# Convolution and memory-key projections in 256-output pieces whose high weight half multiplies both activation halves in one matmul

## The edit

The three convolution layers (c, u, b) become six pieces of 256 outputs and the memory-key layer four, all run by the existing `piece`. `MN` gets the joint layout of both halves that this needs. Of each piece ScalarE copies the second sum (high weight by low activation plus low weight by high activation) from PSUM to SBUF, and VectorE adds the first sum to it (`joined`) and then does the layer's own arithmetic on half-width tiles. The two multiplications by the row scale that the `cc` layer had become one by its square (`rr`) on each half. The convolution taps of each half follow its own `cu` piece. The banks of the gate and branch layers behind are exchanged (0 and 1), which is not shown, and the fetches take the new names.

```diff
-    MN = (at("mn_hi", [P, 8, T], F32R, 144), at("mn_lo", [P, 8, T], F32R, 152))
+    MN = pair("mn", 8, 144)
+    rr = at("rr", [P, T], F32, 180)
...
-    U["cc"], U["cu"], U["cb"] = (cols(w_in, c, 512, 8) for c in (512, 1024, 0))
+    CONV = [f"{name}{g}" for name in ("cc", "cu", "cb") for g in range(2)]
+    for i, name in enumerate(CONV):
+        U[name] = cols(w_in, (512, 1024, 0)[i // 2] + 256 * (i % 2), 256, 8)
...
-    U["mk0"], U["mk1"] = (cols(w_kv, 512 * i, 512, 8) for i in range(2))
+    for i in range(4):
+        U[f"mk{i}"] = cols(w_kv, 256 * i, 256, 8)
...
-        linear("cc", HA, 1, None, a_evac.on("sv"), lambda i: attention(2 + i))
-        linear("cu", HA, 0, None, v_evac.on("sq"), lambda i: attention(4 + i))
-        linear("cb", HA, 1, None, v_evac.on("cc"), lambda i: attention(6 + i))
+        for i, name in enumerate(CONV):
+            free = v_evac.on(CONV[i - 2]) if i >= 2 else (a_evac.on("sv"), v_evac.on("sq"))[i]
+            piece(name, HA, 1 - i % 2, None, free)
+            attention(2 + i)
...
-            free = v_evac.on(("cu", "cb")[g]) if g < 2 else a_stat.on(("gate", g - 2))
+            free = v_evac.on(f"cb{g}") if g < 2 else a_stat.on(("gate", g - 2))
...
-                unit_tm(f"gate{g}", i, HA, g % 2, free if i == 0 else None)
+                unit_tm(f"gate{g}", i, HA, 1 - g % 2, free if i == 0 else None)
...
-        linear("mk0", MN, 2, None, v_evac.on("br12"))
-        linear("mk1", MN, 3, None, v_split.on(("mg", 1)))
+        for i in range(4):
+            piece(f"mk{i}", MN, 2 + i % 2, None, (v_evac.on("br12"), v_split.on(("mg", 1)), v_evac.on("mk0"),
+                                                  v_evac.on("mk1"))[i])
...
-        column_sums("xattn", nsq, 2, v_evac.on("mk0"), v_stat.on(("fold", "xattn")))
+        column_sums("xattn", nsq, 2, v_evac.on("mk2"), v_stat.on(("fold", "xattn")))
...
-        e.wait_ge(*v_evac.on("mk1"))
+        e.wait_ge(*v_stat.on("mk3"))
...
-        for name in ("cc", "cu", "cb"):
-            for u, _, _ in U[name]:
-                hi(u + 2)
-                attention(t)
-                t += 1
-        e.wait_ge(*v_stat.on("conv"))
+        for i, name in enumerate(CONV):
+            hi(U[name][0][0] + 2)
+            e.wait_ge(*whole(name))
+            if i == 0:
+                e.wait_ge(*pe_turn.on("sk"))
+            if i >= 2:
+                e.wait_ge(*v_stat.on(("cc", i - 2) if i < 4 else ("taps", i % 2)))
+            half_sum = (cc if i < 2 else z)[:, 2 * (i % 2):2 * (i % 2) + 2, :]
+            e.activation(half_sum, split_sums(1 - i % 2)[1], ACT.Copy).then_inc(*a_evac.up(name))
+            attention(t)
+            t += 1
+        e.wait_ge(*v_stat.on(("conv", 1)))
...
-        hi(U["mk0"][1][0])
+        hi(U["mk1"][0][0])
...
-        hi(U["mk0"][0][0] + 2)
+
+        def key_half(i):
+            e.wait_ge(*whole(f"mk{i}"))
+            e.activation(xK[:, 2 * i:2 * i + 2, :], split_sums(2 + i % 2)[1], ACT.Copy).then_inc(*a_evac.up(f"mk{i}"))
+
+        hi_for("mk0")
+        key_half(0)
...
-        hi(U["mk0"][1][0] + 2)
...
+        key_half(1)
+        hi_for("mk2")
+        key_half(2)
+        hi_for("mk3")
+        key_half(3)
...
-        lo(U["cc"][0][0] + 2)
-        attention(2)
-        lo(U["cc"][1][0] + 2)
-        attention(3)
-        evac("cc", 1, cc[:, :, :], Rw)
-        e.wait_ge(*v_evac.on("cc"))
-        e.tensor_tensor(cc[:, :, :], cc[:, :, :], rows4(Rw), ALU.mult).then_inc(*v_stat.up("cc"))
-        lo(U["cu"][0][0] + 2)
-        attention(4)
-        lo(U["cu"][1][0] + 2)
-        attention(5)
-        e.wait_ge(*whole("cu"))
-        e.wait_ge(*v_stat.on("cc"))
-        e.tensor_tensor(z[:, :, :], wide(banks[0][:, :]), cc[:, :, :], ALU.mult).then_inc(*v_evac.up("cu"))
-        e.wait_ge(*v_evac.on("cu"))
-        for m in range(4):
+        def joined(name, half_sum, s):
+            e.wait_ge(*a_evac.on(name))
+            e.tensor_tensor(half_sum, split_sums(s)[0], half_sum, ALU.add).then_inc(*v_evac.up(name))
+            e.wait_ge(*v_evac.on(name))
+
+        def taps(m):
...
-                e.scalar_tensor_tensor(out=cc[:, m, s:T], in0=z[:, m, 0:T - s], scalar=wc[i], in1=cc[:, m, s:T],
-                                       op0=ALU.mult, op1=ALU.add).then_inc(*v_stat.up((f"tap {i}", m)))
-                e.wait_ge(*v_stat.on((f"tap {i}", m)))
-        e.wait_ge(s_mk, 16)
-        e.tensor_copy(masks[:, :, :], mk[:, :, :]).then_inc(*v_stat.up("masks"))
-        lo(U["cb"][0][0] + 2)
-        attention(6)
-        lo(U["cb"][1][0] + 2)
-        attention(7)
-        e.wait_ge(*whole("cb"))
-        e.tensor_tensor(cc[:, :, :], wide(banks[1][:, :]), cc[:, :, :], ALU.mult).then_inc(*v_evac.up("cb"))
-        e.wait_ge(*v_evac.on("cb"))
-        e.tensor_tensor(cc[:, :, :], cc[:, :, :], rows4(Rw), ALU.mult).then_inc(*v_stat.up("conv"))
+                mm = e.scalar_tensor_tensor(out=cc[:, m, s:T], in0=z[:, m, 0:T - s], scalar=wc[i], in1=cc[:, m, s:T],
+                                            op0=ALU.mult, op1=ALU.add)
+                if i == 1:
+                    mm.then_inc(*v_stat.up(("tap 1", m)))
+                    e.wait_ge(*v_stat.on(("tap 1", m)))
+                else:
+                    mm.then_inc(*v_stat.up(("tap 0", m) if m % 2 == 0 else ("taps", m // 2)))
+
+        e.wait_ge(*pe_turn.on("sk"))
+        e.tensor_tensor(rr[:, :], Rw[:, :], Rw[:, :], ALU.mult).then_inc(*v_stat.up("r squared"))
+        e.wait_ge(*v_stat.on("r squared"))
+        for i, name in enumerate(CONV):
+            g, s = i % 2, 1 - i % 2
+            r_ = slice(2 * g, 2 * g + 2)
+            c_, z_ = cc[:, r_, :], z[:, r_, :]
+            lo(U[name][0][0] + 2)
+            if i < 2:
+                joined(name, c_, s)
+                e.tensor_tensor(c_, c_, rows4(rr, 2), ALU.mult).then_inc(*v_stat.up(("cc", i)))
+            elif i < 4:
+                joined(name, z_, s)
+                e.wait_ge(*v_stat.on(("cc", g)))
+                e.tensor_tensor(z_, z_, c_, ALU.mult).then_inc(*v_stat.up(("z", g)))
+            else:
+                joined(name, z_, s)
+                e.wait_ge(*v_stat.on(("taps", g)))
+                e.tensor_tensor(c_, z_, c_, ALU.mult).then_inc(*v_stat.up(("gated", g)))
+                e.wait_ge(*v_stat.on(("gated", g)))
+                e.tensor_tensor(c_, c_, rows4(Rw, 2), ALU.mult).then_inc(*v_stat.up(("conv", g)))
+            attention(2 + i)
+            if 2 <= i < 4:
+                e.wait_ge(*v_stat.on(("z", g)))
+                taps(2 * g)
+                taps(2 * g + 1)
+            if i == 3:
+                e.wait_ge(s_mk, 16)
+                e.tensor_copy(masks[:, :, :], mk[:, :, :]).then_inc(*v_stat.up("masks"))
+        e.wait_ge(*v_stat.on(("conv", 1)))
...
-        lo(U["mk0"][1][0])
+        lo(U["mk1"][0][0])
...
+
+        def keys(i):
+            k_ = xK[:, 2 * i:2 * i + 2, :]
+            joined(f"mk{i}", k_, 2 + i % 2)
+            e.tensor_tensor(k_, k_, rows4(Rm, 2), ALU.mult).then_inc(*v_stat.up(f"mk{i}"))
+
...
+        keys(0)
...
-        evac("mk0", 2, xK[:, 0:4, :], Rm)
...
-        evac("mk1", 3, xK[:, 4:8, :], Rm)
+        keys(1)
+        lo_for("mk2")
+        keys(2)
+        lo_for("mk3")
+        keys(3)
...

...
```

More of the change, by code:

```diff
@@ L459, in sync @@
                         bass.AP(scratch, 127 - 16 * g, [[383, 16], [16 * 384, 8], [1, 256]])).then_inc(s_bias, 16)
-        fetch_for("svf", "sq", "cc")
+        fetch_for("svf", "sq", "cc0", "cc1")
         e.dma_start(mk[:, :, :], d["c_masks"].rearrange("p (l n) -> p l n", l=7)).then_inc(s_mk, 16)
-        fetch_for("cu", "cb")
+        fetch_for(*CONV[2:])
         for i in range(6):
@@ L471, in sync @@
             fetch_for_pair(e, fetch, "mo", k)
-        fetch_for("mk0", "mk1", "xq0", "xq1", "mv0", "mv1")
+        fetch_for("mk0", "mk1", "mk2", "mk3", "xq0", "xq1", "mv0", "mv1")
         for k in range(2):
@@ L870, in tensor @@
         e.wait_ge(*v_split.on(("y", 7)))
-        unit_tm("br01", 0, Y, 0, a_stat.on(("gate", 4)), K=4, off=4)
+        unit_tm("br01", 0, Y, 1, a_stat.on(("gate", 4)), K=4, off=4)
         e.wait_ge(*v_split.on(("y", 15)))
-        unit_tm("br02", 0, Y, 1, a_stat.on(("gate", 5)), K=4, off=8)
+        unit_tm("br02", 0, Y, 0, a_stat.on(("gate", 5)), K=4, off=8)
         e.wait_ge(s_x2, 16)
@@ L876, in tensor @@
         turn("x2", x_tm2, 2, 1, v_evac.on("br00"))
-        unit_tm("br10", 0, Y, 0, v_evac.on("br01"), K=4)
+        unit_tm("br10", 0, Y, 1, v_evac.on("br01"), K=4)
         e.wait_ge(*v_stat.on(("merged", 0)))
-        turn("mg", mg, 1, 0, v_evac.on("br02"))
+        turn("mg", mg, 0, 0, v_evac.on("br02"))
         unit_tm("br11", 0, Y, 3, a_evac.on(("x2", 0)), K=4, off=4)
@@ L888, in tensor @@
         both(("mo0", "mo1"), MG, (0, 1), lambda k: v_split.on(("mg", k // 4)),
-             (v_evac.on("br10"), v_split.on(("mg", 0))), turn_merged)
+             (v_split.on(("mg", 0)), v_evac.on("br10")), turn_merged)
         def h_ready(name):
```

(8 more changed lines are left out.)

## The computation

```python
h = rms_norm(x, mix_norm_g[l])                        # x: 256 tokens x 1024
(c_b, c_c, c_u, ...) = split_proj(h @ w_in[l])        # c_*: 512 columns each
z = c_c * c_u
y = conv(z, conv_w)                                   # three causal taps per channel
y_conv = c_b * y
...
kv = rms_norm(mem, mem_norm_g[l]) @ w_kv
k = kv[..., :1024]                                    # memory keys of the cross-attention
```

## Baseline

| | |
|---|---|
| median of 3 runs | 1061.41 us (1060.58 to 1063.93) |
| profiled execution | span 1062.1 us, 16254 instructions |
| TensorE matmul (PE) | 1051.4 us busy, 99% of the span |
| TensorE weight load (PEld) | 959.0 us, 90% |
| VectorE (DVE) | 753.3 us, 71% |
| ScalarE (ACT) | 603.1 us, 57% |
| granted TensorE clock | 9 in all 40 slices (tenths of full speed, 9 is 90% or more) |
| chain that ended last | PE 85%, DVE 6%, ACT 6%, issue 3% |
| of it by line | PE L547 27%, PE L580 21%, PE L582 11%, PE L629 10% |

### Profiler output for the unedited kernel

One profiled execution on the slowest core, in us unless ns is written; L12 is line 12 of the kernel. 1 busy time (PEld: TensorE's weight loads), 2 busy tenths in 40 slices (PEclk: granted clock), 3 DMA queues, 4 the chain that ended last, 5 costly groups with the idle time before them and its releaser, 6 DMA issues.

```text
span 1062.1 us, 16254 instructions
## 1 busy us (share of the span) xinstructions
PE 1051.4 (99%) x6876; PEld 959.0 (90%) x6876; DVE 753.3 (71%) x893; ACT 603.1 (57%) x738; POOL 8.0 (1%) x15
## 2 busy tenths in 40 slices
PE   9999999999999999999999999999999999999998
PEld 8999888889998988888889989999999888888887
DVE  5677755675654677776568898589938988776556
ACT  5554465535444565545447976598655675555443
POOL 3000000000000000000000000000000000000000
PEclk9999999999999999999999999999999999999999
DMA  8964344854544476555565545354444656564641
GB/s 293 222 192 169 119 143 137 238 196 159 199 159 125 153 237 208 170 188 178 179 198 160 164 154 159 120 160 134 145 159 149 199 159 209 187 199 159 209 167 40
DMA packets 141448, 183.07 MB, mean 172 GB/s; under 512 B 14132, under 2 KB 91936, under 8 KB 141376
## 3 DMA queue, kind: packets, MB, share of 16 engines
q1 hardware_dynamic: 141160, 181.83, 53.8%
q10 hardware_dynamic: 216, 0.21, 0.1%
HBM read 180.78 MB, written 1.25 MB: 171 GB/s over the span
## 4 chain that ended last, share of the span: by engine, by line
PE 85%; DVE 6%; ACT 6%; issue 3%; DVEq 0%; ACTq 0%
PE ps L547 27%; PE ps L580 21%; PE ps L582 11%; PE ps L629 10%; PE ps L1015 3%; ACT whi L1197 2%; PE ps L673 2%; PE ps L1144 2%; DVE wlo L1812 2%; PE ps L577 1%; PE ps L675 1%; PE ps L904 1%; PE ps L1030 1%; PE ps L926 1%; PE ps L639 1%
## 5 line engine op out<-in xcount | busy, mean ns | idle before, releaser
L1812 DVE TENSOR_TENSOR wlo<-raw,whi 128x2048 fp32r<-128x2048 f32 (+3 forms) x170 | 378.3, 2228 | 152.0 <-ACT whi L1197 151.5
L1197 ACT ACTIVATE whi<-raw 128x2048 fp32r<-128x2048 f32 (+1 forms) x167 | 310.5, 1863 | 85.7 <-PE ps L547 28.8
L547 PE MATMUL ps<-ha,whi 128*128 128x256 f32 x1264 | 233.4, 287 | 0.3 <-DVE wlo L1812 0.3
L580 PE MATMUL ps<-ha,whi 128*128 128x512 f32 x640 | 224.1, 396 | 0.0
L547 PEld LDWEIGHTS ps<-ha,whi 128*128 128x128 f32 x1264 | 198.8, 193 | 2.1 <-DVE wlo L1812 0.8
L547 PE MATMUL ps<-ha,wlo 128*128 128x256 f32 x632 | 179.3, 284 | 0.0
L582 PE MATMUL ps<-ha,wlo 128*128 128x256 f32 x640 | 178.2, 278 | 0.0
L580 PEld LDWEIGHTS ps<-ha,whi 128*128 128x128 f32 x640 | 120.1, 188 | 28.6
L547 PEld LDWEIGHTS ps<-ha,wlo 128*128 128x128 f32 x632 | 121.8, 193 | 0.0
L582 PEld LDWEIGHTS ps<-ha,wlo 128*128 128x128 f32 x640 | 120.4, 188 | 0.1
L580 PE MATMUL ps<-pr,whi 128*128 128x512 f32 x330 | 116.5, 396 | 0.0
(11 more groups left out here) (404 smaller groups left out, 1739.3 us busy)
## 6 DMA issues: line engine op xcount, KB each, us to landing
raw<-in_w_in SPq DMA_DIRECT2D x54, 1024.0 KB, 5.3
raw<-in_w_ffn_gate SPq DMA_DIRECT2D x11, 1024.0 KB, 5.2
raw<-in_w_ffn_up SPq DMA_DIRECT2D x11, 1024.0 KB, 5.1
raw<-in_w_gate SPq DMA_DIRECT2D x11, 1024.0 KB, 5.2
raw<-in_w_up SPq DMA_DIRECT2D x11, 1024.0 KB, 5.1
raw<-in_w_xkv SPq DMA_DIRECT2D x8, 1024.0 KB, 5.1
raw<-in_w_ffn_down SPq DMA_DIRECT2D x8, 1024.0 KB, 5.0
raw<-in_w_down SPq DMA_DIRECT2D x8, 1024.0 KB, 4.9
```

Source lines behind the costliest of these rows:

```text
L547: mm = e.matmul(ps[0:width, m * T:(m + 1) * T], a[:, kk, m * width:(m + 1) * width], b[:, off + k, :], start=k == 0 and j == 0 and m % 2 = ...
L580: e.matmul(banks[s][:, at_:at_ + 512], wh[:, kk, c], H[2][:, :, k, :], start=k == 0, stop=False, skip_group_check=True)
L1197: e.activation(h, r, ACT.Copy).then_inc(*hi_done.up(n))
L1812: e.tensor_tensor(l, r, h.bitcast(F32), ALU.subtract).then_inc(*lo_done.up(n))
```

## A guess before measuring

The prediction took TensorE's matmul pace to bound the kernel where the change acts. It counted 2.1 us saved less 0.2 us for small new waits, net 1.9 us, giving 1059.5 us, range 1057.6 to 1062.8.

## Measured

The kernel needs nearly the same time, 0.25% more.

The changed kernel takes 1063.56 us (median of 21 runs, 1061.99 to 1067.05) against 1061.37 us of the kernel before (21 runs, 1059.99 to 1063.93). The ratio is 1.0025, 95% interval 1.0017 to 1.0033: slower by 0.25%, 2.2 us by the medians, where 1.9 us less was forecast; the time lies above the range.

A forecast was written before the change was run, and what follows sets the result against it.

The forecast's parts named there:

- what is added lies off the path: Convolution and memory keys: ScalarE's ten copies, 5.3 us, and VectorE's some 5 us net should not hold up TensorE.
- two pieces of lead: Convolution: join and next weight halves should fit in a piece's 5.5 us on TensorE, plus an attention step, with this lead.
- all of it on the path: Convolution and memory keys: TensorE's saving of 2.1 us over 160 weight tiles should all shorten the kernel time.
- The first term: Convolution (96 weight tiles) and memory keys (64): TensorE saves 160 x 0.0133 = 2.1 us by fewer matmuls and weight loads.
- the 24 tiles of the forecast: Feed-forward pieces, already in the new form: 24 tiles from 400.16 to 408.48 us, 0.347 us each, taken as the new pace.
- The strongest way to the other side: Six convolution pieces: TensorE waits 1.1 us at each, 6.6 less 2.1 saved, 1065.9 us; slower by over 0.3%: chance 0.11.

## Review

### Why the prediction was wrong

The main cause of the loss is the place of the new work on VectorE. In the changed kernel the join and the products of each of six pieces stand ahead of the attention step, in a chain of VectorE and ScalarE that had little to spare: weight low half, join, products, row maximum, exponentials, next weight high half, next low half. In the kernel before this chain had the low half of one attention output, that of the third and fourth heads, ready 1.30 us before TensorE took it; in the changed kernel TensorE waits 3.61 us for it. With all six attention steps moved ahead of the joins and nothing else changed, the kernel took 1059.7 us instead of 1063.56 (ratios to the kernel before of 0.9981 and 1.0025), the wait was gone, and the step between the last two weight low halves of the stretch fell from 7.96 to 6.81 us (5.90 in the kernel before). The pieces themselves were no loss.

The step that failed is "what is added lies off the path", with two pieces of lead for the join. It compared the length of the added passes with the length of a piece. Their sum was about right: VectorE is busy 5.5 us more, where 5 was forecast, and ScalarE 4.1, where 5.3 was. But VectorE takes its instructions in order, and in the last step of the stretch it idles twice for ScalarE, 1.05 us for the exponentials and 1.06 for the high half. The changed order left the second gap empty and put 0.68 us of join and 0.69 us for each product on the chain instead, 2.06 us in each of the last two pieces. The low half that TensorE needed at 116.75 us started at 119.80, at the end of those products, though its high half had begun on ScalarE at 115.88. With the last of the six attention steps alone moved ahead of its join it started at 117.74 and TensorE waited 1.6 us, but the time fell only to 1062.9 us. The Trainium skill, in "TensorE: Matmul & The Clock Gate" under "Architectural detail: the array is 16× 32×32, not 1× 128×128", says that ScalarE's and VectorE's queues are strictly first in, first out; this trace agrees, with the low half starting only behind the product of 119.19 us, which lasts 0.69 us.

How the loss adds up, in the stretch from the first attention scores to the last values: 129.83 us before, 132.48 after, 2.65 more. Up to the fifth value step (TensorE multiplies the values of one head in each; the fifth is the one that waits) it is 3.33 more: waits of 3.61 and 0.21 us for the low halves, less what the faster matmuls gave. From the fifth to the sixth step it is 1.72 more (8.84 against 7.12 us): behind the wait the granted clock was at its half level for 3.41 us, which costs half of that, 1.71. From the sixth to the last it is 2.40 less (69.89 against 72.29), because TensorE is then so late that it no longer waits for the chain in the gate layers, which follow the convolution. The memory keys then take off about 0.4, which leaves the measured 2.2.

The second thing that failed is "all of it on the path". In the kernel before TensorE loses about 2.4 us in the gate layers by this difference (the view of waits names 0.9 of it, for probabilities and a weight low half; the rest is not named), so what it gains ahead of them is partly waited away there, and what it loses there is partly forgiven. Both were seen. With the keys alone in pieces the clock happened not to fall at the start of the convolution, TensorE came to the fifth value step 1.52 us earlier than in the kernel before, and only 0.85 us of that was left at the end of the stretch. With the old layers of 512 outputs, and on VectorE only the reading of each layer and its products put ahead of an attention step, TensorE waited 2.8 us for the same low half, and the time was the same, a ratio of 0.9994 (0.9984 to 1.0004). Against the kernel with the keys alone in pieces, whose convolution matmuls and clock there are the same, it came to the fifth value step 2.93 us later and to the last only 0.09. That run also shows that the order alone, with three places of such work instead of six, is not yet a loss.

The first term was mis-sized. The forecast was 2.1 us for 160 weight tiles, 0.360 less 0.347 us each, the new form's pace taken from the feed-forward layers. The pieces have a second pace, 0.353 us, which the memory keys ran at in all four traces that have them in pieces: 64 x 0.0067 = 0.43 us instead of 0.85. It already stood in the trace of the kernel before: the 24 tiles of the forecast end at 408.48 us, and from 410 us on the next pieces took 0.353. The convolution of the changed kernel began at 0.347 and went to 0.354; up to the fourth value step it gained 0.46 us, or 0.67 without the 0.21 us wait, instead of 1.28. Together about 1.1 us.

The strongest way to the other side was named rightly in the prediction, the low half behind join and softmax, but with TensorE waiting about 1.1 us at each of six pieces, 1065.9 us in all. In fact the chain, counted from the first attention scores, was only 0.4 us behind the kernel before ahead of the fifth piece's join; the join and the products of the last two pieces put it 4.5 us behind, and what went beyond the 1.30 us to spare was paid in one wait, of 3.61 us, as TensorE itself came a little earlier.

Left open: the time of the memory keys alone, 0.9987 (0.9978 to 0.9995), is a larger gain than the 0.43 us of the pace, which would be 0.9996 and lies outside the interval by a hair; of the 27 runs of the kernel before timed beside it ten were above 1062.5 us, and none of its own eleven, which can be chance. Open too are why the pieces have two paces, and how much of the changed kernel's loss is the clock. That seems little: with a wait of 1.6 us and no second fall of the clock the time was 1062.9 us, 0.7 less, and of the eleven runs of the changed kernel up to 1063.56 us the five with a mean clock of 0.996 have a median of 1063.19 and the five with 0.998 one of 1063.00. Which fall those at 0.998 lack is not on record, and no run takes away the clock alone.

### What to carry to other kernels

Where two engines feed a third in turns, add up the chain from one hand-over to the next, with the idle gaps, instead of the busy time: new work belongs into the gap in which its engine waits for the other, not ahead of the step that the other waits for. In this kernel a stage in which the busiest engine already waits a little for its feeders swallowed gains made before it, and lateness too, up to about the size of those waits. Ask of each such engine which late item would stop it first, and where that item stands in the queue.

### What was not expected of the hardware

The same pair of matmuls (512 and 256 columns, with their weight loads) ran at 0.3467 or 0.3533 us a tile, in whole stretches of one execution and at a granted clock of 1.00 in both; from 410 to 540 us it was 0.353 in the profiled execution before and 0.347 in the one after. The layers of 256-column matmuls kept 0.360 in the convolution and key layers of the kernel before.

After a wait of 2.2 to 2.3 us of TensorE the granted clock went to its half level in four of six traces (means of 0.79 to 0.83 from 67 to 75 us) and stayed at 1.00 in two. It also stayed at 1.00 behind the waits of 1.6 and 2.8 us near 117 us, and fell behind the one of 3.6 us.
